# Token-major FFN convolution with a DMA-shifted copy, a reordered last chunk and two-term suffix sums

### What is the reference?

```python
def conv_ffn(h, w_gate, w_up, conv_w, conv_b, w_down):
    S = h.shape[1]
    g_pre = h @ w_gate
    gp = jnp.pad(g_pre, ((0, 0), (CONV_WIDTH - 1, 0), (0, 0)))
    gc = conv_b
    for k in range(CONV_WIDTH):
        gc = gc + gp[:, k:k + S] * conv_w[k]
    return (jax.nn.silu(gc) * (h @ w_up)) @ w_down
...
    # in stick_breaking_attention
    log_keep = jnp.where(mask, jax.nn.log_sigmoid(-z), 0.0)
    log_keep_between = lax.cumsum(log_keep, axis=3, reverse=True) - log_keep
    a = jnp.where(mask, jnp.exp(jax.nn.log_sigmoid(z) + log_keep_between), 0.0)
...
    # in each layer
    f = conv_ffn(h, w_ffn_gate[i], w_ffn_up[i], ffn_conv_w[i], ffn_conv_b[i], w_ffn_down[i])
    x = x + rmsnorm(f, norm_g[i, 3])
```

### What was edited?

The FFN's convolution is done token-major on the staged copy. The tokens of the FFN are reordered, even ones in tile 0 and odd ones in tile 1, when `h` is written, so that a step of one token is the other tile or the other tile one partition further. The step by one partition is a DMA from one half of `st` to the other; the taps are loaded for each chunk pair as rows repeated over the partitions. Only the product `mf` is turned, and its transposes write the columns back in token order. The inverse norms are brought into the same order by two small matmuls. Separately, the last four pieces of the last down chunk are multiplied for token tile 0 first and for tile 1 after it, and each tile is normalised, added and stored by itself. In the stick-breaking heads the suffix sums are taken as matmuls of two fp32r terms in place of one f32 operand.

```diff
     def post(k, names, feeds):
 
         last = at(names[3])
-        for c, n in enumerate(names):
+        for c, n in enumerate(names if feeds else names[:3]):
             do(at(n), "ychunk", k, c, on="act dve")
         do(at(names[3], 1), "warm", k, on="act")
+        do(at(names[0], 5), "gain_row", k, on="sp")
+        if not feeds:
+            for t in range(2):
+                do(last, "last_tile", t, on="act dve")
+            return
         do(last, "post", k, on="act dve")
-        do(at(names[0], 5), "gain_row", k, on="sp")
-        late = [0, 0, 0, 0] if not feeds else [0, 0, 1, 2]
+        late = [0, 0, 1, 2]
         for c in range(4):
             if c:
                 do(last + late[c], "xscale", k, c, on="act")
             do(last + late[c], "xadd", k, c, on="dve")
             for j in (2 * c, 2 * c + 1):
-                if feeds:
-                    do(last + feeds[j], "turnx", k + 1, j, on="pe act dve")
-        if feeds:
-            for c in range(4):
-                do(last + feeds[7] - 3 + c, "xsq", k + 1, c, on="act")
-            do(last + feeds[7] + 1, "rx", k + 1, on="act dve")
+                do(last + feeds[j], "turnx", k + 1, j, on="pe act dve")
+        for c in range(4):
+            do(last + feeds[7] - 3 + c, "xsq", k + 1, c, on="act")
+        do(last + feeds[7] + 1, "rx", k + 1, on="act dve")
+        if k % 2 == 0:
+            do(last + feeds[7] + 3, "rxturn", k + 1, on="pe dve")
 ...
     def ffn_steps(l):
+        def evacuate(name, tick):
+            k = len(s.staged)
+            s.staged.append((name, None, "ffn", 0, "p"))
+            do(tick, "evac", k, on="act")
+
         for i in range(PAIRS):
             n = PAIRS * l + i
-            after = at(f"g{l}.{i + 1}", 0) if i + 1 < PAIRS else at(f"d{l}0", 0)
-            up = at(f"u{l}.{i}", 0)
-            stage(f"g{l}.{i}", up + 1, "ffn", banks=(4, 5))
-            do(up + 1, "convA", n, on="act")
-            do(up + 2, "convB", n, on="dve")
-            do(up + 4, "silu", n, on="act")
-            stage(f"u{l}.{i}", after + 1, "ffn", banks=(6, 7))
-            do(after + 1, "gateup", n, on="dve")
-            do(after + 2, "midhi", n, on="act")
-            do(after + 3, "midlo", n, on="dve")
+            g = at(f"g{l}.{i}") + (2 if i == 0 else 0)
+            for part in range(2):
+                do(g - 2 + part, "taps", n, part, on="sp")
+            evacuate(f"g{l}.{i}", g)
+            do(g + 8, "shift", n, on="sp")
+            for part in range(6):
+                do(g + 3 + part, "conv", n, part, on="dve")
+            do(g + 9, "silu", n, on="act")
+            evacuate(f"u{l}.{i}", g + 10)
+            do(g + 11, "gateup", n, on="dve")
+            do(g + 12, "turnmid", n, on="pe")
+            do(g + 13, "midhi", n, on="act")
+            do(g + 14, "midlo", n, on="dve")
 ...
+        def by_parity(f, a):
+
+            return a.rearrange("p (m j) -> p j m", j=2) if f % 2 else a
+
+        def ordered(f, a):
+            return a.rearrange("p (j m) -> p j m", j=2) if f % 2 else a
 ...
+            def taps_row(n, part):
+
+                l, i = divmod(n, PAIRS)
+                if i:
+                    sp_.wait_ge(conv_done, n)
+                else:
+                    sp_.wait_ge(y_gain, 8 * (2 * l + 1))
+                rs_ = slice(2 - 2 * part, 4 - 2 * part)
+                sp_.dma_start(taps[:, rs_, :], A["taps"][l, i][:, rs_, :]).then_inc(s_taps, 16)
+
+            def shift(n):
+
+                k = FFN[2 * n]
+                sp_.wait_ge(staged, 2 * k + 2)
+                sp_.dma_start(st[1:P, (k + 1) % 2, :, :], st[0:P - 1, k % 2, :, :]).then_inc(s_shift, 16)
+                sp_.dma_start(st[0:1, (k + 1) % 2, :, :], A["zeros"]).then_inc(s_shift, 16)
 ...
+            for t in range(2):
+                for c in range(4):
+                    sp_.wait_ge(x_new, 8 * 3 + 4 * t + c + 1)
                     sp_.dma_start(A["out"][:, t, c * W:(c + 1) * W], x[:, t, c * W:(c + 1) * W]).then_inc(s_out, 16)
-            sp_.wait_ge(s_out, 16 * 7)
+            sp_.wait_ge(s_out, 16 * 8)
 ...
+            def apart(c, p, n):
+
+                u = operand[c.x]
+
+                def tile(t, n, p):
+                    k = n % RING
+                    for q in range(2):
+                        w_hi, w_lo = (w[k][:, q * W:(q + 1) * W] for w in (hi, lo))
+                        out, kt = B[c.banks[t]][:, :], c.kts[p] + q
+                        add(out, u[:, kt, 0, half(t)], w_hi, False, False)
+                        add(out, u[:, kt, 0, half(t)], w_lo, False, False)
+                        m = add(out, u[:, kt, 1, half(t)], w_hi, False, p == len(c.kts) - 1 and q == 1)
+                    return m
+
+                if n == APART[0]:
+                    for i, n0 in enumerate(APART):
+                        pe_.wait_ge(lo_done, n0 + 1)
+                        m = tile(0, n0, p + i)
+                    m.then_inc(tile0_done, 1)
+                tile(1, n, p).then_inc(piece_done, 1)
 ...
+            def turnmid(n):
+                pe_.wait_ge(mf_done, 2 * n + 2)
+                for b in range(2):
+                    take(4 + b, mid_done, 2 * n + b + 1)
+                    for q in range(2):
+                        out = B[4 + b][:, q * T:(q + 1) * T].rearrange("p (m j) -> p j m", j=2)
+                        for j in range(2):
+                            at = (2 * b + q) * P
+                            m = tr(out[:, j, :], mf[:, j, at:at + P], ident)
+                    m.then_inc(mturned, 1)
+
+            def rxturn(f):
+
+                take(5, rxp_done, f + 1)
+                pe_.wait_ge(rx_done, f + 1)
+                for j in range(2):
+                    m = add(B[5][:, 2 * j:2 * j + 2], cst[:, C_PERM + j * P:C_PERM + (j + 1) * P], rx[:, :], j == 0)
+                m.then_inc(rxp_ready, 1)
 ...
             def stickB(hd):
                 S = B[4]
+                pe_.wait_ge(neg_done, 1)
                 pe_.wait_ge(sp_ready, hd + 1)
-                add(S[:, 0:T], neg_l, sp[:, 0:T], False, False)
-                add(S[:, P:T], neg_ones, sp[:, T:T + P], False, False)
-                add(S[:, T:T + P], neg_l, sp[:, T:T + P], False).then_inc(c_ready, 1)
+                for w in (sph, spl):
+                    add(S[:, 0:T], neg[:, 0:P], w[:, 0:T], False, False)
+                    add(S[:, P:T], neg[:, P:2 * P], w[:, T:T + P], False, False)
+                    m = add(S[:, T:T + P], neg[:, 0:P], w[:, T:T + P], False, w is spl)
+                m.then_inc(c_ready, 1)
 ...
+                act(neg[:], cst[:, C_NEGL:C_NEGL + 2 * P], ACT.Copy).then_inc(neg_done, 1)
 ...
-                    m = act(h[:, kt, 0, :], B[6 + j % 2][:, q * T:(q + 1) * T], ACT.Copy,
+                    m = act(ordered(f, h[:, kt, 0, :]), by_parity(f, B[6 + j % 2][:, q * T:(q + 1) * T]), ACT.Copy,
 ...
+                elif scale == "p":
+                    act_.wait_ge(rxp_done, 2 * (FFN.index(k) // (2 * PAIRS)) + 2)
+                    if FFN.index(k) % 2:
+                        act_.wait_ge(conv_done, FFN.index(k) // 2 + 1)
 ...
+            def last_tile(t):
+                act_.wait_ge(y_sq, 30)
+                if t:
+                    act_.wait_ge(piece_done, TICKS)
+                else:
+                    act_.wait_ge(tile0_done, 1)
+                act(mf[:, t, :], B[PLAN.chunks["d13"].banks[t]][:, :], ACT.Square, accum_out=ss[:, t, 3:4]).then_inc(y_sq, 1)
+                act_.wait_ge(tot_done, 4 + t)
+                act(root[:, t:t + 1], tot[:, t:t + 1], ACT.Sqrt, bias=col(C_EPS), scale=1.0 / D).then_inc(root_y, 1)
+                act_.wait_ge(rpost_done, 4 + t)
+                for c in (1, 2, 3):
+                    act_.wait_ge(y_gain, 31 + t if c == 3 else 30)
+                    act(y[:, c, t, :], y[:, c, t, :], ACT.Copy, scale=rpost[:, t:t + 1]).then_inc(y_scaled, 1)
 ...
-            def convA(n):
-                l, i = divmod(n, PAIRS)
-                if n >= 1:
-                    act_.wait_ge(mf_done, 2 * n)
-                for b in range(2):
-                    act_.wait_ge(turned, 2 * FFN[2 * n] + b + 1)
-                    for q in range(2):
-                        f = 4 * i + 2 * b + q
-                        m = act(cv[:, b, q * T:(q + 1) * T], B[4 + b][:, q * T:(q + 1) * T], ACT.Identity,
-                                scale=conv[:, l, f, 2:3], bias=conv[:, l, f, 3:4])
-                    m.then_inc(cv_done, 1)
-
             def silu(n):
-                for b in range(2):
-                    act_.wait_ge(conv_done, 2 * n + b + 1)
-                    act(cv[:, b, :], cv[:, b, :], ACT.Silu).then_inc(silu_done, 1)
+                act_.wait_ge(conv_done, n + 1)
+                for t in range(2):
+                    act(cv[:, t, :], cv[:, t, :], ACT.Silu).then_inc(silu_done, 1)
 
             def midhi(n):
                 l, i = divmod(n, PAIRS)
                 for b in range(2):
-                    act_.wait_ge(mf_done, 2 * n + b + 1)
```

(156 more changed lines are left out.)

### Where does the old version spend its time?

How to read it: one execution, slowest core, us unless ns; L and a number is a source line. 1 busy time by engine, 2 the same in 40 slices (tenths; PEclk the granted TensorE clock), 3 DMA queues, 4 the chain that set the end, 5 groups by cost and what they waited for, 6 DMA issues and landing times.

```text
span 2312.7 us, 26784 instructions
## 1 busy us (share of the span) xinstructions
PE 2281.9 (99%) x10618; PEld 1889.9 (82%) x10618; DVE 1300.7 (56%) x1664; ACT 1200.4 (52%) x1642; POOL 19.8 (1%) x21
## 2 busy tenths in 40 slices
PE   8999999999999999999999999999999999999998
PEld 7888888788888888888888877778888888888886
DVE  6555455655555555444566677656555555554444
ACT  6545664654555555443574544446455545544443
POOL 0000000000000000000030000000000000000000
PEclk9999999999999999999999999999999999999999
DMA  8555556566566656676655843355656656666664
GB/s 278 176 159 163 168 167 194 152 187 186 182 190 185 183 181 213 187 227 200 193 181 172 270 132 94 126 164 171 184 182 190 185 183 183 191 205 193 193 195 137
DMA packets 116205, 422.36 MB, mean 183 GB/s; under 512 B 13297, under 2 KB 13297, under 8 KB 115313
## 3 DMA queue, kind: packets, MB, share of 16 engines
q1 hardware_dynamic: 115472, 417.98, 58.7%
q10 hardware_dynamic: 432, 2.15, 0.2%
q0 software_dynamic: 176, 0.53, 0.1%
HBM read 418.51 MB, written 2.10 MB: 182 GB/s over the span
## 4 chain that ended last, share of the span: by engine, by line
PE 94%; DVE 4%; ACT 1%; DMA 0%; issue 0%; SPq 0%; DVEq 0%; ACTq 0%
PE bank L497 91%; PE bank L606 2%; DVE lo L1029 1%; PE bank L588 1%; DMA raw<-in_mem 0%; DVE ps L1236 0%; ACT hi L782 0%; DVE st L1092 0%; ACT ps L973 0%; DVE blkf L1197 0%; DVE ropeD L1089 0%; DVE x L1117 0%; DVE o L1136 0%; ACT ps L969 0%; ACT psc L969 0%
## 5 line engine op out<-in xcount | busy, mean ns | idle before, releaser
L1029 DVE TENSOR_TENSOR lo<-raw,hi 128x1024 fp32r<-128x1024 f32 x776 | 943.7, 1224 | 850.7 <-ACT hi L782 848.6
L497 PE MATMUL bank<-hi,h 128*128 128x512 f32 x3904 | 1242.0, 394 | 2.8 <-DVE h L1055 1.7
L782 ACT ACTIVATE hi<-raw 128x1024 fp32r<-128x1024 f32 x776 | 819.1, 1060 | 737.1 <-PE bank L497 716.7
L497 PEld LDWEIGHTS bank<-hi,h 128*128 128x128 f32 x3904 | 735.4, 188 | 154.9 <-issue 2.5
L497 PE MATMUL bank<-lo,h 128*128 128x512 f32 x1952 | 762.1, 390 | 0.0
L497 PE MATMUL bank<-hi,mid 128*128 128x512 f32 x1408 | 434.2, 389 | 0.0
L497 PEld LDWEIGHTS bank<-lo,h 128*128 128x128 f32 x1952 | 368.1, 189 | 72.5
L497 PEld LDWEIGHTS bank<-hi,mid 128*128 128x128 f32 x1408 | 264.4, 188 | 54.7
L497 PE MATMUL bank<-lo,mid 128*128 128x512 f32 x704 | 273.9, 389 | 0.0
L497 PE MATMUL bank<-hi,o 128*128 128x512 f32 x512 | 164.1, 394 | 1.1 <-DVE o L1137 1.1
L497 PEld LDWEIGHTS bank<-lo,mid 128*128 128x128 f32 x704 | 132.2, 188 | 27.4
(11 more groups left out here) (196 smaller groups left out, 1034.8 us busy)
## 6 DMA issues: line engine op xcount, KB each, us to landing
raw<-in_gate SPq DMA_DIRECT2D x176, 512.0 KB, 4.3
raw<-in_up SPq DMA_DIRECT2D x176, 512.0 KB, 3.6
raw<-in_down SPq DMA_DIRECT2D x176, 512.0 KB, 4.2
raw<-in_in SPq DMA_DIRECT2D x136, 512.0 KB, 3.9
raw<-in_out SPq DMA_DIRECT2D x64, 512.0 KB, 3.6
raw<-in_mem SPq DMA_DIRECT2D x31, 512.0 KB, 4.4
raw<-in_cmp SPq DMA_DIRECT2D x16, 512.0 KB, 4.2
x<-in_x ACTq DMA_DIRECT2D x2, 1024.0 KB, 8.8
```

What stands on the lines that cost most here:

```text
L497: return mm(out, lhsT, rhs, start=first, stop=last, skip_group_check=True)
L782: act(hi[k][:, 0:w], raw[k][:, 0:w], ACT.Copy).then_inc(hi_done, 1)
L1029: tt(lo[k][:, 0:w], raw[k][:, 0:w], hi[k][:, 0:w].bitcast(F32), ALU.subtract).then_inc(lo_done, 1)
```

### How long did it take before?

| | us |
| --- | --- |
| time, median of 3 (lowest to highest) | 2313.47 (2313.46 to 2314.83) |
| the profiled execution's own time | 2314.53 |
| its span in the trace | 2312.7 |
| PE busy | 2281.9 (99%) |
| DVE busy | 1300.7 (56%) |
| ACT busy | 1200.4 (52%) |
| DMA packets' time on queue q1, share of 16 engines' span | 58.7% |
| chain that ended last: PE at L497, at L606 | 91%, 2% |
| granted TensorE clock, mean | 0.995 |

### What happened to the run time?

Slower: a run takes 13.1% more time than it did.

The kernel takes 2617.42 us (median of four, 2615.09 to 2618.46) where the one before takes 2313.52: a ratio of 1.131, 95% interval 1.129 to 1.133. It is 304 us slower; 24 us faster was forecast.

A forecast was written before the change was run, and what follows sets the result against it. The prediction took TensorE to bound the kernel, busy 2281.9 of 2312.7 us. Savings of 19.4 (transposes), 2.4 (suffix sums) and 2.6 us (end) sum to 24 us, giving 2289 us, between 2282 and 2299.

The forecast's parts named there:

- the shift by its bytes: FFN convolution: 1.5 MB of shifts and taps beside 8 MB of weights lies beside TensorE's path.
- the ring of weight buffers: FFN weight queue: the ring runs far enough ahead to swallow a delay of a tick, about 2.7 us.
- rival to the slow side: FFN: shift and tap loads delay weights, TensorE waits over 1.2 us per pair, near 2320 us; chance of slower 0.06.
- The rival's other condition: FFN: alternatively, transposes with strided columns cost twice as much, ending near 2320 us; chance of slower 0.06.
- Transposes: FFN: one group of eight instead of two in each of 22 chunk pairs, 0.88 us each, 19.4 us less.
- The feared cost of strided columns: FFN: the slow rival's condition that transposes with strided columns cost twice as much; chance of slower 0.06.
- Suffix sums: Stick-breaking heads: two fp32r terms save 0.2 us of TensorE per head from 0.88, 2 to 3 us for twelve.
- The end: Kernel's end: tile 0 done while tile 1 is multiplied halves the remaining additions, about 2.6 us less.

### Why was the prediction wrong?

**The main cause.** The change copies 127 of 128 partitions of a staged chunk to their neighbours, 508 KB, as one DMA of 127 rows. That DMA ran at 20 to 31 GB/s with under a tenth of the sixteen DMA engines busy. The weight pieces issued behind it were complete only after it: in one pair the first landed 27 us after the issue of the copy (682.37 to 709.15 us), and VectorE, which has to split the pieces for TensorE, waited 17.23 us for it. TensorE stood still for about 11 us in each of the 22 pairs, 248 us in all. With nothing changed but that the same rows go as two DMAs, of 112 and 15, the kernel took 2312.92 us in place of 2617.42. With the copy left out it took 2312.05, so the bytes themselves cost nothing that can be told from the spread of the runs. The Trainium skill, page "DMA: Bandwidth & Descriptors", section "Why a DMA increments its semaphore by 16 and not by 1", states the rule: a DMA is spread over the largest number up to 16 that divides its slowest dimension, and 127 partitions give one engine. The trace agrees, with the share and the rate above and with the run of 112 and 15 rows. No run tried another cut, so that divisibility is what decides is the page's word.

**The step that failed.** The prediction counted the shift by its bytes, 1.5 MB with the taps beside 8 MB of weights, and held that the ring of weight buffers would swallow a delay of a tick, 2.7 us. It gave the transfer no duration, and that is the step that failed. The copy alone takes about 21 us (0.52 MB at 25 GB/s, an estimate), and the first weights behind it landed 27 us after its issue. In that pair TensorE's split weights lasted 18 us from the issue of the copy (682.37 to 700.16). The room until the copy is read is shorter still, 12 us: with 112 and 15 rows it is issued at 717.43 and read at 729.39 without a wait. The prediction's rival to the slow side did name shift and taps holding the weight queue, but at over 1.2 us per pair, near 2320 us; the mechanism was there and its size was off about tenfold. (The rival's other condition, transposes at twice the cost, would by the prediction's own 19.4 us have given 2289 + 19.4 = 2308 us and not 2320.)

**Two ways into the stall.** In the changed kernel the weights waited in the same queue behind the copy (16.68 us to land where the median before is 4.3); when they had come, VectorE read the copy without a wait. With the copy issued from ScalarE's queue the weights came sooner, but VectorE waited for the copy, 15.78 us in one pair, at the convolution's step, which stands ahead of the next split in its program, and the kernel took 2624.54 us in one run. Leaving out the 4 KB row of zeros, at whose issue SyncE stood for 9.4 us, changed nothing (2617.39 us in one run).

**The clock.** After 11 us of standing still TensorE ran at the 1.2 GHz level for some matmuls, 0.43 us each in place of 0.23 (granted clock 0.85 in that stretch, 1.00 in the next). 48 matmuls took 13.07 us after the stall and 10.91 later; 22 x 2.16 = 48 us, if every stall cost what this one did. With 112 and 15 rows TensorE is busy for 2282.7 us in place of 2334.0, so the stalls cost 51 us of busy time. 252 us of idle time and 52 us of longer busy time make the 304.

**The expected gain, in part right, went into a slower operand.** Even without stalls the kernel stood at 2312.92 us and not at 2289. The three terms of the forecast are in the traces:

- Transposes: one group of eight per pair is gone, and one costs 1.11 us with a matmul as it did before: 0.88 x 22 = 19.4 us, as forecast. The feared cost of strided columns did not come.
- Suffix sums: 0.68 us per head in place of 0.88, 2.4 us for twelve heads, as counted.
- The end: 7.1 us from the last matmul to the end of the span in place of 11.5, 4.4 us less where 2.6 was forecast. Only the additions had been counted.

What took them back was not in the sum at all. The change drops and adds small tiles, and so moves the region of `mid`, `o` and `amem` from a multiple of 128 bytes to an odd multiple of 32. TensorE loads these as stationary operands, and the matmuls on `mid` then start 0.2339 us after one another in place of 0.2273. At that pace for all 3264 matmuls on the three operands it is 21.5 us. Adding 32 bytes ahead of the region in the kernel before, and nothing else, made it 19.6 us slower (2334.0 us, with 2314.39 beside it). Adding them in the change, with the copy as 112 and 15 rows, gave 2299.45 us, 14.9 us faster than before. The pace there is 0.2295: that region starts at a multiple of 64 that is none of 128. The rest, 3264 x 2.2 ns = 7 us, should come back with a start like that of before; this was not run. That 128 bytes is the step is inferred from starts of three kinds, and why the start sets the pace stays open. About 3 us more go to a new wait of TensorE for the product `mf` (3.0 us in that run): 19.4 + 2.4 + 4.4 - 7 - 3 = 16 us, near the 14.9 measured. Without the 32 bytes the same sum is 19.4 + 2.4 + 4.4 - 21.5 - 3.7 = 1.0 us, and the kernel with 112 and 15 rows was 1.1 us faster than the 2314.00 beside it.

### What carries over to other kernels?

Before a DMA is put on a tuned path, give it a duration of its own, by how its rows divide over the engines and not by its bytes alone, and compare that with the room until its reader; here 127 rows in one piece cost 304 us and 112 + 15 rows nothing that can be measured. A slow transfer can delay the stream of weights as here, from the same queue, or through a reader that stands ahead of the weights' own work in an engine's program, so look at both. When small tiles come or go, compare where the large operands start before and after: a gain of 1% can vanish in 32 bytes.

### What did the runs show of the hardware that was not expected?

- One DMA of 127 rows from SBUF to SBUF ran at 20 to 31 GB/s, and the next DMA's issue on the same queue took 9.39 us; after the cut into 112 and 15 rows it took 0.86 us.
- The start of a stationary fp32r operand sets TensorE's pace: 0.2273 us per 128x512 matmul for a start at 136320 bytes (a multiple of 128), 0.2295 at 137024 (of 64), 0.2339 at 136992 and 136352 (of 32). The weight loads' own durations show nothing of it: 188 ns median before and with the shift left out.
- Narrow fp32r matmuls did not get the wide ones' pace: the six of a head (two of 256 columns, four of 128) take 0.68 us where 1024 columns at 0.23 us per 512 would take 0.46.
